# A transformer block on 8 cores: attention work reordered, the second gate summed on TensorE, the last residual split among the last weight pieces

### What does this kernel compute?

```
mod = c_act @ w_ada + b_ada;  sh1, sc1, gt1, sh2, sc2, gt2 = split(mod, 6)
h   = rmsnorm(x, g_mix) * (1 + sc1) + sh1
mix = concat(latent attention of h (4 heads), trailing means of h over 2, 4, 8, 16 tokens, mixed) @ w_o
x   = x + gt1 * mix
h   = rmsnorm(x, g_ffn) * (1 + sc2) + sh2
ff  = (silu(h @ w_gate) * (h @ w_up)) @ w_down        # 1024 -> 2816 -> 1024
x   = x + gt2 * ff
out = rmsnorm(x, g_final)
```

### What does the change do?

The diff is cut to its core.

- Order of the stream: the four `GT2_` pieces stand behind 4, 10, 16 and 22 pieces of gate and up (before: behind 6, 14, 22 and 4 of `down`).
- They are summed by TensorE (`sums(2, q)`, between the gate/up chunks) instead of VectorE; VectorE adds the bias once, and `second_gate` spreads the sums over all rows with two products.
- The first FFN piece comes in two halves, the last in three parts (512, 256, 256 KB, split as four quarters afterwards); the three pieces before it come whole.
- `APART`: the second column half of `down` is closed after 14 of its 22 blocks; the last 8 blocks go to two banks of their own. VectorE adds the first half, and what was closed of the second, to the residual before it splits the last piece; two narrow sums stay behind it.
- ScalarE issues the first store itself.
- Attention: latent scores of head 0 first, ScalarE alone copies the transposed probabilities, `scores(3)` and `pool_mix` one place sooner, the value weights `WUV` and the pool weights `WPL` loaded ahead of the first gate's pieces; GpSimd makes the trailing means for all groups at once.
- The final gain is spread in the FFN with plain f32 products, instead of ahead of the second norm; the first FFN piece is split later.

```diff
@@ -69,10 +69,10 @@
 GU = [("gu", i) for i in range(2 * NCH)]
 DOWN = [("down", i) for i in range(FT // 2)]
 STREAM = MODS[SC1] + MODS[SH1] + MODS[SC2] + MODS[GT1_] + [("wo", q) for q in WO_ORDER[:2]] + MODS[SH2]
-STREAM += GU[:6] + MODS[GT2_][:1] + GU[6:14] + MODS[GT2_][1:2] + GU[14:] + MODS[GT2_][2:3] + DOWN[:4] + MODS[GT2_][3:] + DOWN[4:]
+STREAM += GU[:4] + MODS[GT2_][:1] + GU[4:10] + MODS[GT2_][1:2] + GU[10:16] + MODS[GT2_][2:3] + GU[16:] + MODS[GT2_][3:] + DOWN
 PIECE = {p: i for i, p in enumerate(STREAM)}
-READER = ["dve" if k == "ada" and i // 4 in (SC2, GT1_, GT2_) else "pe" for k, i in STREAM]
+READER = ["dve" if k == "ada" and i // 4 in (SC2, GT1_) else "pe" for k, i in STREAM]
 SLOTS = 9
 PIECE_W = 2048
@@ -82,12 +82,13 @@
 PASSES = ((HI, LO), (HI, HI), (LO, HI))
 FFN = GU + DOWN
 HI_SLOTS = 4
-QUARTERED = len(FFN) - 4
+LAST = len(FFN) - 1
+APART = FT - 8
 def split_parts(n):
-    return 2 if n < QUARTERED else 4
+    return 4 if n == LAST else 2
 def two_pi_parts():
...
@@ -266,10 +267,11 @@
         i, many = PIECE[FFN[n]], split_parts(n)
         cols = [slice(q * PIECE_W // many, (q + 1) * PIECE_W // many) for q in range(many)]
-        second = sum(STREAM[z] in FFN[QUARTERED:] for z in range(i % SLOTS, i + 1, SLOTS))
         there = [(ring_in[i % SLOTS], 16 * (i // SLOTS + 1))] * 2
-        if many == 4:
-            there = there[:1] + [(half_in[i % SLOTS], 16 * second)] + [(late_in[2 * (n - QUARTERED) + q], 16) for q in range(2)]
+        if n == 0:
+            there = [(sem, 16) for sem in first_in]
+        if n == LAST:
+            there = [(late_in[q], 16) for q in (0, 0, 1, 2)]
         return [(x, *y) for x, y in zip(cols, there)]
     def parts_before(n):
@@ -289,11 +291,15 @@
         def piece(i):
             if i >= SLOTS:
                 sp.wait_ge(*used(*STREAM[i - SLOTS]))
-            if STREAM[i] not in FFN[QUARTERED:]:
+            if STREAM[i] in (FFN[0], FFN[LAST]):
+                first = STREAM[i] == FFN[0]
+                for q, there in enumerate(first_in if first else late_in):
+                    cols = (slice(0, 1024), slice(1024, 2048) if first else slice(1024, 1536), slice(1536, 2048))[q]
+                    sp.dma_start(RING[:, i % SLOTS, cols], stream[i, :, cols]).then_inc(there, 16)
+                if first:
+                    sp.sem_inc(ring_in[i % SLOTS], 16)
+            else:
                 sp.dma_start(RING[:, i % SLOTS], stream[i]).then_inc(ring_in[i % SLOTS], 16)
-            else:
-                for cols, there, _ in parts_of(FFN.index(STREAM[i])):
-                    sp.dma_start(RING[:, i % SLOTS, cols], stream[i, :, cols]).then_inc(there, 16)
         sp.dma_start(CC[:], consts).then_inc(S["cc_in"], 16)
         piece(0)
...
-            if STREAM[i] == ("wo", WO_ORDER[0]):
+            if STREAM[i] == ("ada", 4 * GT1_):
                 sp.wait_ge(S["shp_ready"], 1)
                 sp.wait_ge(S["k_done"], 4)
                 sp.dma_start(WUV[:], w_uv).then_inc(S["uv_pool_in"], 16)
                 sp.dma_start(WPL[:], w_pool).then_inc(S["uv_pool_in"], 16)
-            if STREAM[i] == ("ada", 4 * GT2_):
+            if STREAM[i] == ("ada", 4 * GT2_ + 3):
                 sp.wait_ge(S["bias_zero"], 2)
-                sp.dma_start(SUMG[1][0:1], b_gates[1:2]).then_inc(S["bg_in"], 16)
+                for hf in range(2):
+                    sp.dma_start(BIAS[64 * hf:64 * hf + 1], b_gates[1:2, half(hf)]).then_inc(S["bg_in"], 16)
+            if STREAM[i] == ("gu", 5):
+                sp.wait_ge(S["wo_done"], 3)
+                sp.dma_start(GROW[0:1], g_final).then_inc(S["gfin_in"], 16)
             if STREAM[i] == ("ada", 4 * SH2):
...
@@ -501,8 +511,8 @@
                            bias=NEGM[:, h:h + 1], accum_out=SUM[:, h:h + 1]).then_inc(S["exp_done"], 1)
         def turned(h):
-            act.wait_ge(S["p_T"], 2 * h + 1)
-            act.activation(PT[:, h, 0:4].rearrange("p t n -> p (t n)"), PS[:, 4, :], ACT.Copy).then_inc(S["pt_act"], 1)
+            act.wait_ge(S["p_T"], h + 1)
+            act.activation(PT[:, h].rearrange("p t n -> p (t n)"), PS[:, 4:6, :].rearrange("p a n -> p (a n)"), ACT.Copy).then_inc(S["pt_act"], 1)
         def sums_diag(h):
...
@@ -578,18 +588,16 @@
                 act.activation(XN[:, cols], src[:, cols], ACT.Square, scale=D ** -0.5, accum_out=SS2[:, 3 * i + z:3 * i + z + 1]).then_inc(done, 1)
         act.activation(STD[:, 0:1], ONES[:, 0:1], ACT.Sqrt)
-        gate_high(0)
-        w_hi(0, slice(0, 1))
+        gate_high()
         gate_out(0, GT1[:, half(0)])
         gate_out(1, GT1[:, half(1)])
-        w_hi(0, slice(1, 2))
         squares(0)
         deviation(0)
         eight_rows(1)
-        w_hi(1, slice(0, 1))
+        w_hi(0, slice(0, 1))
         act.wait_ge(S["mod_ready"], 1)
         act.wait_ge(S["g2_ready"], 1)
...
@@ -632,23 +641,24 @@
                 a_turned(j - 1)
             w_hi(2 * j + 4)
             w_hi(2 * j + 5)
-            if j == 1:
+            if j == 6:
                 act.wait_ge(S["gfin_done"], 1)
                 for hf in range(2):
                     act.activation(GFIN[:, half(hf)], PS[:, hf, :], ACT.Copy).then_inc(S["gfin_out"], 1)
         a_turned(NCH - 1)
         act.activation(STD[:, 1:2], ONES[:, 0:1], ACT.Sqrt)
         for n in range(2 * NCH + 4, len(FFN)):
-            if n == 2 * NCH + 6:
-                gate_high(1)
+            if n == LAST - 1:
+                gate_out(2, GT2[:, half(0)])
+                gate_out(3, GT2[:, half(1)])
             w_hi(n)
-        gate_out(2, GT2[:, half(0)])
-        gate_out(3, GT2[:, half(1)])
         squares(1)
         deviation(1)
         act.wait_ge(S["rs3_ready"], 1)
         act.wait_ge(S["xg_ready"], 1)
         act.activation(XO[:, half(0)], XG[:, half(0)], ACT.Copy, scale=NV[:, 2, 3:4]).then_inc(S["fin_act"], 1)
+        act.wait_ge(S["fin_act"], 1)
+        act.dma_start(out[:, half(0)], XO[:, half(0)]).then_inc(S["out_done"], 16)
...
@@ -848,10 +855,6 @@
             dve.wait_ge(S["exp_done"], h + 1)
             dve.reciprocal(RSUM[:, h:h + 1], SUM[:, h:h + 1]).then_inc(S["rsum_ready"], 1)
-
-        def turned(h):
-            dve.wait_ge(S["p_T"], 2 * h + 2)
-            dve.tensor_copy(PT[:, h, 4:8].rearrange("p t n -> p (t n)"), PS[:, 5, :]).then_inc(S["pt_dve"], 1)
         def latent_out(h):
@@ -863,30 +866,26 @@
                                      ALU.mult).then_inc(S["ol_ready"], 1)
-        mod_sums(2)
+        mod_sums(1)
         row_max(0)
-        mod_sums(1)
         row_max(1)
         inverse_sum(0)
-        turned(0)
         mod_sums(1)
         row_max(2)
         inverse_sum(1)
         mod_sums(1)
         latent_out(0)
-        turned(1)
-        mod_sums(2)
+        mod_sums(1)
         row_max(3)
         inverse_sum(2)
+        mod_sums(1)
         latent_out(1)
-        turned(2)
         inverse_sum(3)
         mod_sums(3)
         latent_out(2)
-        turned(3)
-        mod_sums(3)
+        mod_sums(4)
         latent_out(3)
-        mod_sums(3)
+        mod_sums(4)
         def w_lo(n, which=slice(None)):
...
@@ -952,8 +949,10 @@
         second_rows(2)
         h2_low(slice(0, 2), 1)
+        w_lo(0, slice(0, 1))
         second_rows(6)
         h2_low(slice(2, 4), 2)
+        w_lo(0, slice(1, 2))
         h2_low(slice(4, 8), 3)
         w_lo(1)
...
@@ -972,27 +975,25 @@
             if j >= 1:
                 a_lo(j - 1)
             w_lo(2 * j + 5)
-            if j in (0, 4, 8, 10):
-                mod_sums(2)
         a_lo(NCH - 1)
         for n in range(2 * NCH + 4, len(FFN)):
+            if n == LAST:
+                dve.wait_ge(S["down_done"], 1)
+                dve.wait_ge(S["gate_out"], 3)
+                gated_sum(half(0), PS[:, 0, :], X).then_inc(S["xo_ready"], 1)
+                dve.wait_ge(*used("down", (FT + APART - 1) // 4))
+                dve.wait_ge(S["gate_out"], 4)
+                gated_sum(half(1), PS[:, 1, :], X)
             w_lo(n)
-            if n == 2 * NCH + 6:
-                gate_low(1)
-
-
-        def gated_sum(cols, product, onto):
-            then(dve.tensor_tensor(GATED[:, cols], product, GT2[:, cols], ALU.mult))
-            return dve.tensor_tensor(XO[:, cols], onto[:, cols], GATED[:, cols], ALU.add)
-
-        for z, cols in enumerate(THREE):
-            if z == 1:
-                dve.wait_ge(S["down_done"], 2)
-                dve.wait_ge(S["gate_out"], 4)
-                then(gated_sum(half(1), PS[:, 1, :], X))
-            dve.wait_ge(S["down_done"], z + 1 + (z > 0))
-            dve.wait_ge(S["gate_out"], 3)
-            gated_sum(cols, DOWN_OUT[z], XO if z else X).then_inc(S["xo_ready"], 1)
+            if n == 2 * NCH + 4:
+                dve.wait_ge(*used("ada", 4 * GT2_ + 3))
+                dve.wait_ge(S["bg_in"], 48)
+                dve.tensor_tensor(EV[:], PS[:, SUM_BANK[2], :], BIAS[:], ALU.add).then_inc(S["ev_ready"], 1)
+
+
+        for z in (1, 2):
+            dve.wait_ge(S["down_done"], z + 1)
```

(116 more changed lines are left out.)

123 lines of the change are left out of this document (51 added, 72 removed).

### What did one profiled run look like?

One profiled execution on the slowest core, in us unless ns is written; L12 is line 12 of the kernel. 1 busy time (PEld: TensorE's weight loads), 2 busy tenths in 40 slices (PEclk: granted clock), 3 DMA queues, 4 the chain that ended last, 5 costly groups with the idle time before them and its releaser, 6 DMA issues.

```text
span 240.9 us, 3166 instructions; the slowest of 8 cores (238.3 to 240.9 us)
## 1 busy us (share of the span) xinstructions
PE 209.6 (87%) x1138; PEld 166.3 (69%) x1138; DVE 189.8 (79%) x293; ACT 128.5 (53%) x218; POOL 30.8 (13%) x53
## 2 busy tenths in 40 slices
PE   7589999889978978499999989999999779899840
PEld 7358889379966877376486868887876558677640
DVE  3473776577979878965779999999888888879692
ACT  2036330045482626005779996856767378496742
POOL 5000000012139866000100000000000000000022
PEclk9799999999999999999999999999999958999995
DMA  6999999999999999999999999999999999999402
GB/s 127 307 326 347 339 346 337 340 335 353 336 336 336 339 327 316 326 332 333 354 335 357 337 344 341 351 347 333 329 305 346 348 337 333 341 246 296 165 0 87
DMA packets 12702, 74.52 MB, mean 309 GB/s; under 512 B 1415, under 2 KB 1543, under 8 KB 4494
## 3 DMA queue, kind: packets, MB, share of 16 engines
q1 hardware_dynamic: 12686, 74.31, 92.6%
HBM read 73.78 MB, written 0.52 MB: 308 GB/s over the span
## 4 chain that ended last, share of the span: by engine, by line
DMA 40%; PE 28%; DVE 15%; SPq 8%; issue 3%; ACT 3%; POOL 0%; DVEq 0%; ACTq 0%
DMA RING<-in_stream 28%; DMA WPL<-in_w_pool 12%; PE PS L1325 9%; DVE RINGLO L896 7%; PE PS L1252 6%; PE PS L1382 6%; SPq L293 5%; DVE SUMG L795 4%; PE PS L1017 2%; SPq L296 2%; DVE GATED L985 1%; SPq L304 1%; DVE RING L790 1%; PE PS L1025 1%; DVE XO L986 1%
## 5 line engine op out<-in xcount | busy, mean ns | idle before, releaser
L896 DVE TENSOR_TENSOR RINGLO<-RING,RINGHI 128x1024 fp32r<-128x1024 f32 (+1 forms) x74 | 78.3, 1106 | 11.0 <-ACT RINGHI L560 11.0
L560 ACT ACTIVATE RINGHI<-RING 128x1024 fp32r<-128x1024 f32 (+1 forms) x74 | 67.9, 963 | 27.2 <-DMA RING<-in_stream 26.2
L1325 PE MATMUL PS<-RINGLO,H2THI 128*128 128x512 f32 x80 | 32.3, 404 | 1.9 <-DVE RINGLO L896 1.8
L1325 PE MATMUL PS<-RINGHI,H2TLO 128*128 128x512 f32 x80 | 31.3, 391 | 0.0
L1325 PE MATMUL PS<-RINGHI,H2THI 128*128 128x512 f32 x80 | 31.2, 390 | 0.0
L1063 PE MATMUL PS<-WKVS,XT 128*128 128x192 f32 x128 | 23.6, 333 | 0.1
L1063 PEld LDWEIGHTS PS<-WKVS,XT 128*128 128x128 f32 x128 | 20.5, 190 | 3.8 <-issue 2.9
L795 DVE SCALAR_TENSOR_TENSOR SUMG<-RING,CS,SUMG 128x1024 f32<-128x1024 f32 x16 | 22.6, 1413 | 0.5
L1382 PE MATMUL PS<-RINGLO,ATHI 128*128 128x512 f32 x42 | 18.3, 436 | 3.4 <-DVE RINGLO L896 1.9
L1325 PEld LDWEIGHTS PS<-RINGLO,H2THI 128*128 128x128 f32 x80 | 15.0, 188 | 6.3 <-DVE RINGLO L896 1.9
L423 POOL TENSOR_TENSOR XG<-XO,GFIN 128x512 f32<-128x512 f32 x2 | 2.5, 1264 | 116.1 <-DVE XO L986 116.1
(11 more groups left out here) (245 smaller groups left out, 360.2 us busy)
## 6 DMA issues: line engine op xcount, KB each, us to landing
RING<-in_stream SPq DMA_DIRECT2D x55, 1024.0 KB, 18.2
XT<-in_x_t SPq DMA_DIRECT2D x4, 1024.0 KB, 19.7
RING<-in_stream SPq DMA_DIRECT2D x16, 256.0 KB, 17.1
WPI<-in_w_pin SPq DMA_DIRECT2D x2, 1024.0 KB, 15.8
WO<-in_w_o SPq DMA_DIRECT2D x2, 1024.0 KB, 20.3
WQ<-in_w_q SPq DMA_DIRECT2D x1, 1024.0 KB, 35.1
WKV<-in_w_kv SPq DMA_DIRECT2D x1, 768.0 KB, 9.3
WUQ<-in_w_uq SPq DMA_DIRECT2D x1, 768.0 KB, 17.4
```

Source lines behind the costliest of these rows:

```text
L560: act.activation(RINGHI[:, n % HI_SLOTS, cols], RING[:, PIECE[FFN[n]] % SLOTS, cols], ACT.Copy).then_inc(S["w_hi"], 1)
L896: dve.tensor_tensor(RINGLO[:, slot, cols], RING[:, slot, cols], RINGHI[:, n % HI_SLOTS, cols].bitcast(F32), ALU.subtract).then_inc(S["w_lo ...
L1325: ins = pe.matmul(PS[:, GU_BANK[j % 3], :], H2T[a][:, 4 * kh + k], w[b][:, k], start=(kh == 0 and k == 0 and z == 0), stop=(kh == 1 and k ...
```

### How fast was the old version?

| what | before |
|---|---|
| time, median of 3 | 242.91 us (242.61 to 243.2) |
| profiled execution: its time, and its span on the slowest core | 242.69 us, 240.9 us |
| spans of the 8 cores | 238.3 to 240.9 us |
| busy: PE, DVE, ACT, POOL | 209.6, 189.8, 128.5, 30.8 us |
| read from HBM | 73.78 MB, 308 GB/s over the span |
| packets in all, and those under 2 KB, under 8 KB | 12702, 1543, 4494 |
| ring pieces issued whole (1024 KB), and as quarters (256 KB) | 55, and 16 |
| chain that ended last, by engine | DMA 40%, PE 28%, DVE 15%, SP queue 8% |

### Did it help?

The edit cost 1.3% of the run time.

The changed kernel takes 246.17 us (median of 4, 246.04 to 247.85) against 243.06 us for the kernel before beside it: ratio 1.0127, 95% interval 1.0094 to 1.0161, or 3.1 us slower.

A forecast was written before the change was run, and what follows sets the result against it. The prediction took transfers to bound the kernel up to the last slices. Gains of 3 + 2.6 + 0.5 + 0.3, or 6.4 us, less 0.6 us allowed for the gate, gave 237.1 us, range 234.6 to 240.4.

The forecast's parts named there:

- The end: After the last slices' transfers: last landing 3 us sooner, and 2.5 us of sums behind the last split instead of 5.1.
- The second gate on TensorE: Gate pieces cost TensorE under 4 us in all, one ahead of the last gate/up pieces; 0.6 us of gain lost.
- The forecast's other side: Through half the down stage: TensorE waits longer, its clock falls, costing about 14 us, ending near 247; chance of slower 0.06.
- Attention and value weights: Attention reorder and earlier value weights act where transfers stay saturated, so nothing was counted for them.
- The eight accumulations taken from VectorE: Work removed from VectorE where transfers stay saturated, so nothing was counted for it.
- The two stores: At the output: the two stores no longer share an issuer, a gain of 0.3 us.
- The 0.5 us for fewer parts that bunch: At the end of the kernel: fewer queued parts bunch, a gain of perhaps 0.5 us.

### Why was the prediction wrong?

It said 237.1 us; measured were 246.17 against 243.06 before, 3.1 us slower.

- **The end, 6 us of the forecast: the step that failed.** The forecast was that the last landing moves 3 us ahead, and that only 2.5 us of sums are left behind the last split instead of 5.1, since both large sums are done between the last two pieces. These two came for the most part: the slices that had moved 246, 296 and 165 GB/s move 342, 189 and 1, the last landing, as a mean over the cores of one profiled execution each, went from 227.3 to 225.2 us, and from the last split to the end of the narrow sums it is 2.9 us instead of 5.0. (The 227.06 us from which the forecast counted was one quarter in the chain, not the last: the last one on that core, issued at 216.0, took 12.9 us and landed at 228.9.) What failed is a step taken for granted: that the last split follows the last landing as closely as before. It ended 1.5 us behind it, and now ends 7.6 us behind it. The forecast took VectorE to be free between the last two pieces. It isn't: on the slowest core, with the last part in at 226.2 us, it splits the last piece but one until 227.6, and the large sums, with a wait for TensorE between them, hold it until 232.7, when the last split begins. Landing 2.1 us sooner, split 6.1 us later behind it, sums 2.1 us shorter: the narrow sums end 1.9 us later than before. With the end of the change put in alone the kernel took 244.59 us against 243.83, ratio 1.0022 (0.9992 to 1.0051). So the end gives nothing.
- **VectorE alone does not set it either.** With the end alone and the large sums left out, the last split ended 2.6 us sooner (mean of cores, one execution each) but the narrow sums only 1.5, since TensorE's last products, 5.41 us of them on the slowest core, then were the late ones; ratio 0.9983 (0.9927 to 1.0039). With these sums behind the split it was 1.0029 (0.9974 to 1.0084). Two engines are full at this end, and work moved from one place of it to another does not leave it.
- **The second gate on TensorE, forecast at 0.6 us: mis-sized.** On the slowest core the four sums took 1.19 us each and the spreading 1.72, 6.5 us in place of 0.9, where the forecast had under 4. TensorE now works from 127.1 to 236.7 us without a wait, and since the second large sum waits for it (2.41 us on the slowest core), the last split does too. With the gate back on VectorE, its pieces at their old places in the stream and all else changed, the kernel took 244.98 us against 246.61 for the change beside it: ratios 1.0033 and 1.0102, so this part is 0.7 of the 1.0%, or 1.6 us.
- **The final gain: a term that the forecast does not have.** The change spreads the final gain in the FFN stage, with plain f32 products whose operand has one row. On the slowest core they take 2.31 us, and the 24 products behind them 7.83 us where 24 others at a clock of 0.81 take 6.52, since the clock falls to 0.50 for about 3 us: 3.6 us in all, in the stretch in which TensorE never waits. No run leaves this out. With the gate back on VectorE it is still there, and the ratio is 1.0033; so what it costs beside the gate is not shown.
- **The clock: the way in which the time rose was not the one named.** The forecast's other side was 247 us by a clock at 1.2 GHz after TensorE had waited, costing 14 us (which, added to 237.1, would be 251 and not 247). The time is near it by luck, the mechanism is another: TensorE did not wait, and its clock was granted at 0.81 in stretches in which it was busy throughout, between the two levels; at 1.2 GHz it was for about 3 us, behind the final gain. The kernel before meets the 0.81 too (mean clocks of 0.87 to 0.91 on 84 of 176 cores) and loses 1.0 us by it; the change loses 2.2 us. With FFN weights of zero the mean clocks were 0.95 to 0.99 in nine runs of ten and the time 244.97 us, against 246.61 for the change beside it: the clock is worth 1.6 us. We take them for the same 1.6 as the gate's, since either one lets TensorE be in time for the second large sum, and then the end, which is no faster than before, sets the time again: from the last landing to the narrow sums it is 9.8 us with the zero weights and 9.3 with the gate on VectorE, near the 9.7 of the end alone, where the change has 10.5 and 11.7 in its two profiles. No run has both. What the Trainium skill says in "TensorE: Matmul & The Clock Gate", Part 1, "Seeing it yourself", bears on this: a peak-current limit takes the clock to 13/16 of full, and all-zero operands don't trip it. The trace agrees with the first by its 0.81, and with the second as far as zero FFN weights show it; that it takes a whole die at once is not what these runs show (below).
- **Attention and value weights: forecast as nothing, and no cost was found.** Transfers stayed at their full rate through all of it; with these parts, the final gain and the end changed, and the gate as before, the ratio is 1.0033, with the end alone 1.0022. The eight accumulations taken from VectorE were not tried by themselves.
- **The two stores, forecast at 0.3 us: right.** From the end of the narrow sums to the last instruction it is 5.5 us instead of 5.8 (mean of cores). The 0.5 us for fewer parts that bunch cannot be told apart.

The main cause, outright: the new end is worth nothing, because the large sums stand ahead of the last split on a VectorE that is still busy with the piece before (with the end alone 9.7 us from the last landing to the narrow sums instead of 6.5, while the landing is 1.6 us sooner); and the second gate's work takes TensorE's last slack, so that at the granted clock of 0.81 it is late for a sum that stands ahead of the last split: 1.6 us more, given back by either the clock or the gate. That the new end gives nothing and what the gate costs is shown by runs; why the end gives nothing is read from the traces. Quarters with the sums ahead of the split, and the change without the final gain in the FFN, were not run. The remaining 0.8 us or so (ratio 1.0033) is not cleanly told from zero.

### What carries over to other kernels?

Work that is moved ahead of the last load is free only if its engine rests there; look at what stands in that engine's queue from the last landings on, and at which engine is next in line if it is relieved. A sum that waits for another engine should not stand in a queue ahead of work that waits for nothing. And an engine without slack passes a low clock on to whatever waits for it: before its last slack is filled, count it at the lowest clock that the runs list, not at the one of the profile at hand. A small product moved into such an engine is to be counted with what it does to the clock of the products behind it.

### What did the runs show of the hardware?

- TensorE is granted 0.81 for stretches of 10 us and more while it is busy throughout, with 24 products in 6.52 us instead of 5.74 at a nearly full clock. It falls and comes back within one execution: cores 4 to 7 of the change had 0.81 at 30 to 40 us, and core 6 had 0.81 at 180 to 190 us and 0.96 at 190 to 200.
- Over the runs, cores share it in pairs: one run of the kernel before lists 0.89 and 0.89, 0.97 and 0.95, 0.96 and 0.97, 0.90 and 0.88 for cores 0 to 7. In all 102 runs that list their clocks, the two cores of a pair are never more than 0.04 apart. The profiled execution of the kernel before, with TensorE as busy, listed 0.95 to 0.98 on all cores.
- It depends on the data: with FFN weights of zero the same instructions were granted 0.95 to 0.99 on all cores in nine runs of ten (in the tenth cores 0 and 1 had 0.85 and 0.86), and TensorE's idle time came back as 9.9 us of waits.
- The clock can fall to 1.2 GHz though TensorE does not wait, as on core 6 of the change, at 0.50 from 162.8 to 165.5 us. Behind the four plain f32 products of one row that spread the final gain (2.0 to 2.6 us), products started 0.43 us apart, instead of 0.23 or 0.26, for about 3 to 6 us: on 2, 6, 4 and 4 of the 8 cores in profiles of the change, the change once more, the change with zero weights and the change with the gate on VectorE. Behind the old spreading, four products in about 1.2 us, none of the 16 cores in the profiles of the kernel before and of the end alone shows it.
- The parts of the last piece count as landed only with their last share. With the end put in alone, 263 GB/s fell to 80, 47, 26 and 6 over 4 us, and the last part landed at 226.6 us, with nearly all bytes there by 223. The Trainium skill, "DMA: Bandwidth & Descriptors", "Why a DMA increments its semaphore by 16 and not by 1", says that only the full count means that all data has landed; the trace agrees with it by these two times. The kernel before, in quarters, ends with such a trickle too: 171, 125, 64 and 4 GB/s over 1.15 us each.
